# Sample attention scores on TensorE: the waits for two copies of transposed keys put ahead of both column tiles

## Chip, core and metric

The kernel runs on one core of a Trainium2 chip. The metric is the device time of one launch in microseconds (us). The engines are TensorE (PE for its matmuls, PEld for its weight loads), VectorE (DVE), ScalarE (ACT), GpSimd (POOL) and SyncE (SP, which issues transfers).

## What is computed

The program is one step of a two-layer decoder trunk for a prompt of 512 tokens and for 8 samples of 8 new tokens each, whose past of 4096 positions lies in paged caches. The part that matters here is the attention of one sample against cached keys, in the selection branch and in the window branch:

```python
def sel_block(args):
    q_b, i_b, t_b = args
    g = kvb[bi, gi, i_b].reshape(B, qb, NSA_KV, n_sel * SEL_BLOCK, 2, NSA_HD)
    ...
    s = jnp.einsum('bqghd,bqgkd->bqghk', q_b, g[..., 0, :]).astype(jnp.float32) * scale - slopes[None, None, :, :, None] * dd[:, :, :, None, :]
    pr = masked_softmax(s, (dd >= 0)[:, :, :, None, :])
    return jnp.einsum('bqghk,bqgkd->bqghd', pr.astype(g.dtype), g[..., 1, :])
```

Everything else (four feed-forward halves, the pooling and gating mixer, the compressed-block branch, the prompt's own attention) stands around it and is not touched.

## The kernel before

Each engine has one instruction stream written out by hand, and the streams meet only at semaphores (`wait_ge`, `then_inc`). The order of the work on an engine is the order in the source.

The samples are worked through one after the other. For sample `b`, `attend(b)` runs over 12 units `a`: the cached window (a = 0, WINC), the compressed blocks (a = 1), two small units of 8 new keys (a = 2, 3) and eight pieces of 512 keys of the paged cache (a = 4 to 11). The cached window and the eight pieces are the pieces in `CHUNK`, nine in a sample. Between two `attend` come the sample's compressions (`compress`). The first seven samples run in a hardware loop, the last is written out once more.

A piece goes through these steps. A transfer brings 128 rows with 4 keys and values each into a slot: for the window SP issues it, for the eight pieces POOL issues an indirect gather (L675) once `slc_free` says that the slot is free. `keys` (L1930) transposes the keys on TensorE (the matmuls carry L1773, the transposition helper): four transposes into PSUM bank 0 for the key heads 0 and 1 (gp = 0), four into bank 1 for the heads 2 and 3 (gp = 1). ACT copies bank 0 to `kTc[:, c % 2, 0, :]` and raises `t_act` (L858); DVE copies bank 1 to `kTc[:, c % 2, 1, :]` and raises `t_dve` (L1214). In the trace both copies read `big<-psum`, because `kTc` lies in the room named `big`.

`scores` (L1947) then multiplies queries and keys: for gp = 0 a matmul with 64 stationary columns into PSUM partitions 0 to 63, for gp = 1 one into partitions 64 to 127 of the same bank (L1966). These two are the piece's two column tiles, called the pair below. Each is an fp32 matmul of 512 moving columns and shows as two records, its two passes, each with its own weight load. The second tile raises `sc_ready`, and DVE's scale, mask and maximum (L1375) wait for that alone; nobody waits for the first tile by itself.

TensorE's order in `attend` is written out: for each `a` it issues `scores(a + 2)`, then `output(a)` (L2002, probabilities by values, after which it frees the slot at L2009), then `keys(a + 3)`, then `transposes(a + 1)` (L1981, of the probabilities). ACT's exponential is L870 and its copy of transposed probabilities L879. The big feed-forward matmuls of the kernel carry L1517.

Of the kernel before, what the change touches and what calls it, by code (L numbers as in the profile page):

```python
# [139 lines left out]
def bass_hybrid_trunk_step(nc, a, consts, cdram, outs):  # L140
# [6 lines left out]
    with ctx:  # L147
# [13 lines left out]
        def sem(name):  # L161
            return ctx.enter_context(nc.semaphore(name))
# [4 lines left out]
        def C(name):  # L167
            o, w = consts[name]
            return cst[:, o:o + w]
# [33 lines left out]
        def bank(z, n=512):  # L203
            return psum[:, z * 512:z * 512 + n]
# [174 lines left out]
        t_act = sem("t_act")  # L379
# [45 lines left out]
        R0 = 16 + 2 * TT  # L425
# [1081 lines left out]
        def _(pe):  # L1507
# [422 lines left out]
            def keys(b, o, a):  # L1930

                c = CHUNK[a]
                if a == WINC:
                    pe.wait_ge(win_full, b * 16 + (o * 16 + 16))
                else:
                    pe.wait_ge(slc_full[c % 4], b * 32 + 16 * ((c - 1) // 4 + 1))
                for gp in range(2):
                    t_round(b * (SR // 2) + (R0 // 2 + o * (SR // 2) + 16 + c), gp == 0,
                            [(bank(gp)[:, p * P:(p + 1) * P],
                              slc_slots[c % 4][:, p * ROW + gp * P:p * ROW + (gp + 1) * P]) for p in range(4)])  # L1940

            def attend(b):

                ub = b * SU
                hb_ = b * (SR // 2)

                def scores(a):  # L1947
                    if a > 1:
                        pe.wait_ge(soft, ub + (NU + a - 1))
                    for gp in range(2):  # L1950
                        if a == CMPU:
                            w, rhs = NB, kc[:, gp, :]
                            pe.wait_ge(cv_sb, b * 2 + 3)
                        elif a in CHUNK:
                            c = CHUNK[a]
                            w, rhs = 512, kTc[:, c % 2, gp, :]
                            pe.wait_ge(t_act, hb_ + (R0 // 2 + 16 + c + 1))
                            if gp == 1:
                                pe.wait_ge(t_dve, hb_ + (R0 // 2 + 16 + c + 1))
                        else:  # L1960
                            w, rhs = DT, kT[:, 0 if a == SLCN else 1, gp, bass.ds(b * DT + TP, DT)]
                        if a in (WINN, SLCN):
                            last = pe.matmul(bank(2 + a % 2)[:, 0:w], qb[:, gp, :], rhs, start=gp == 0, stop=gp == 1)
                        else:
                            rows = slice(gp * 64, (gp + 1) * 64)
                            last = pe.matmul(bank(2 + a % 2)[rows, 0:w], qb[:, gp, rows], rhs, start=True, stop=True)  # L1966
                    last.then_inc(sc_ready, 1)

                def parts(a):

                    if a == CMPU:
                        return [(P, 0, P), (NB - P, P, NB - P)]
                    if a in CHUNK:
                        return [(P, p * P, P) for p in range(4)]
                    return [(DT, 0, DT)]

                def transposes(a):
                    pe.wait_ge(p_norm if a == CMPU else p_ready, b + 1 if a == CMPU else ub + (NU + a + 1))
                    pe.wait_ge(pt_sb, ub + (NU + a - 1))
                    for j, (m, c0, w) in enumerate(parts(a)):  # L1980
                        last = pe.transpose(bank(4 + a % 2)[0:m, j * P:(j + 1) * P], sp3[:, a % 3, c0:c0 + w], ident)  # L1981
                    last.then_inc(ptp_ready, 1)

                def output(a):
                    pe.wait_ge(pt_sb, ub + (NU + a + 1))
                    pe.wait_ge(o_done, ub + (NU + a - 1))
                    if a == 1:
                        pe.wait_ge(imp_done, b + 1)
                    if a == WINN:
                        pe.wait_ge(vn_full, b * 32 + 32)  # L1990
                    for j, (m, c0, w) in enumerate(parts(a)):
                        if a == CMPU:
                            rhs = vc[0:m, j, :]
                        elif a in CHUNK:
                            rhs = slc_slots[CHUNK[a] % 4][:, j * ROW + 256:j * ROW + 512]
                        else:
                            rhs = vnew[0:DT, 0 if a == SLCN else 1, :]
                        if a in (WINN, SLCN):
                            last = pe.matmul(bank(6 + a % 2, 256), pts[0:m, a % 2, 0:P], rhs, start=True, stop=True)
                            continue  # L2000
                        for g in range(KV):
                            last = pe.matmul(bank(6 + a % 2, HD)[g * 32:(g + 1) * 32],  # L2002
                                             pts[0:m, a % 2, j * P + g * 32:j * P + (g + 1) * 32],
                                             rhs[:, g * HD:(g + 1) * HD],
                                             start=j == 0, stop=j == len(parts(a)) - 1)
                    last.then_inc(o_ready, 1)
                    if a in CHUNK:
                        pe.wait_ge(o_ready, ub + (NU + a + 1))
                        pe.sem_inc(slc_free, 1)  # L2009

                pe.wait_ge(q_set, b * 4 + 4)
                scores(0)
                scores(1)
                transposes(0)
                pe.wait_ge(cv_sb, b * 2 + 4)
                for a in range(SU):
                    if a + 2 < SU:
                        scores(a + 2)
                    output(a)
                    if a + 3 in CHUNK:  # L2020
                        keys(b, 0, a + 3)
                    if a + 1 < SU:
                        transposes(a + 1)
                    if a == 0:
                        pe.matmul(bank(7, NB), C("hsum"), sp3[:, CMPU % 3, 0:NB], start=True, stop=True)\
                            .then_inc(imp_ready, 1)
# [49 lines left out]
```

## Time and profile before

| what | us |
|---|---|
| median of 3 runs | 3688.27 |
| lowest and highest of them | 3683.37, 3706.64 |
| the profiled execution, its own time | 3694.29 |
| its span, first to last instruction | 3692.5 |
| eight `attend` stages together, in that span | 432.06 |
| PE busy in the span | 3374.9 |
| DVE, ACT, POOL busy in the span | 1195.9, 943.0, 922.8 |

The profile is of one execution. A row of the timeline gives the start from the begin of the span, the duration, the engine, the source line, the operation, what it writes and reads, the shape, how many instructions are merged in the row, and in brackets the engine's idle time before it with what ended it. Ends of matmuls are modelled. The granted clock (PEclk) is the share of full speed that TensorE's throttle granted, 1.00 or 0.50 at any moment, which are the levels of 2.4 and 1.2 GHz.

### The profile page before, as it was taken

What the parts mean: (1) busy time and instruction counts of PE and PEld (TensorE: products, weight loads), DVE (VectorE), ACT (ScalarE), POOL (GpSimd) and SP (SyncE); (2) the same over time, 40 slices, a digit from 0 to 9 for tenths busy, and PEclk for the clock granted to TensorE, in tenths of its full rate; (3) what the DMA queues carried; (4) which work ended last, traced back from release to release, by engine and by line L of the source; (5) the groups of instructions that cost most, each with busy time, mean ns of one, the idle gap of its engine ahead of it and who ended that gap; (6) DMA issues with size and microseconds to landing.
All of it is one profiled execution on the core that took longest, in us unless ns stands there. A gap on an engine that the chain in (4) does not pass through costs nothing.

```text
span 3692.5 us, 55302 instructions
## 1 busy us (share of the span) xinstructions
PE 3374.9 (91%) x22568; PEld 2823.2 (76%) x22568; DVE 1195.9 (32%) x2545; ACT 943.0 (26%) x1470; POOL 922.8 (25%) x416
## 2 busy tenths in 40 slices
PE   7999999799997999899899989889888988789997
PEld 7999866799997999789776655545545545589996
DVE  3211424421244211510366433433343343332125
ACT  2111210311223111221145433332332333131112
POOL 3333400433324333452100000101111110143433
PEclk9999999899998999999579989999999999899998
DMA  6232311223222232320400133523433342422320
GB/s 145 69 96 70 94 48 57 71 62 103 63 83 69 66 99 59 87 67 27 155 1 24 51 121 114 193 105 122 159 136 114 136 162 89 103 69 66 100 69 33
DMA packets 349481, 328.45 MB, mean 89 GB/s; under 512 B 47685, under 2 KB 328517, under 8 KB 331552
## 3 DMA queue, kind: packets, MB, share of 16 engines
q1 hardware_dynamic: 313560, 178.48, 17.3%
q0 software_dynamic: 21872, 142.00, 10.7%
q10 hardware_dynamic: 13920, 6.14, 0.7%
q8 instruction: 95, 1.56, 0.2%
q14 instruction: 34, 0.28, 0.0%
HBM read 320.36 MB, written 14.58 MB: 91 GB/s over the span
## 4 chain that ended last, share of the span: by engine, by line
PE 85%; DVE 6%; DMA 3%; ACT 3%; issue 3%; POOL 0%; ACTq 0%; DVEq 0%; SPq 0%; PEldq 0%; POOLq 0%
PE psum L1517 52%; PE psum L1902 12%; PE psum L1773 4%; PE psum L1828 3%; PE psum L1731 2%; PE psum L1966 2%; PE psum L1861 2%; PE psum L1839 2%; DMA ring<-in_cache_l_slc_kv,idx_cur 1%; DMA extra<-in_cache_l_slc_kv,idx_cur 1%; PE psum L2002 1%; PE psum L1511 1%; PE psum L1981 1%; DVE x_lo L1091 1%; DVE yT L1102 1%
## 5 line engine op out<-in xcount | busy, mean ns | idle before, releaser
L1517 PE MATMUL psum<-x_hi,w_sp 128*128 128x288 f32 x5888 | 1034.8, 297 | 81.9 <-DVE x_lo L1091 74.7
L578 POOL TENSOR_TENSOR w_sp<-ring,w_sp 128x2048 fp32r<-128x2048 f32 (+2 forms) x162 | 680.1, 4198 | 1294.0 <-ACT w_sp L732 1294.0
L1517 PEld LDWEIGHTS psum<-x_hi,w_sp 128*128 128x128 f32 x5888 | 874.7, 191 | 88.1 <-issue 67.0
L1517 PE MATMUL psum<-x_lo,w_sp 128*128 128x288 f32 x2944 | 633.9, 297 | 0.0
L1517 PE MATMUL psum<-h_hi,w_sp 128*128 128x288 f32 (+1 forms) x2816 | 500.7, 297 | 0.1
L1517 PEld LDWEIGHTS psum<-x_lo,w_sp 128*128 128x128 f32 x2944 | 479.0, 191 | 0.0
L1902 PE MATMUL psum<-x_room 128*128 128x510 f32 x1024 | 445.4, 593 | 10.4 <-ACT x_room L858 10.4
L1517 PEld LDWEIGHTS psum<-h_hi,w_sp 128*128 128x128 f32 (+1 forms) x2816 | 415.7, 188 | 10.7 <-issue 10.5
L732 ACT ACTIVATE w_sp<-ring 128x2048 fp32r<-128x2048 f32 (+1 forms) x162 | 275.5, 1701 | 443.6 <-PE psum L1517 405.1
L1902 PEld LDWEIGHTS psum<-x_room 128*128 128x128 f32 x1024 | 191.9, 190 | 245.1 <-issue 232.9
L1067 DVE TENSOR_TENSOR h_hi<-act_tmp,psum 128x576 f32 (+1 forms) x88 | 66.3, 754 | 852.6 <-ACT act_tmp L766 852.6
L1517 PE MATMUL psum<-h_lo,w_sp 128*128 128x288 f32 (+1 forms) x1408 | 300.6, 295 | 0.0
L766 ACT ACTIVATE act_tmp<-psum 128x576 f32<-128x576 f32 x88 | 57.4, 653 | 866.2 <-PE psum L1517 866.2
L1517 PEld LDWEIGHTS psum<-h_lo,w_sp 128*128 128x128 f32 (+1 forms) x1408 | 226.1, 188 | 0.0
L1030 DVE SCALAR_TENSOR_TENSOR yT<-yT,psum 128x576 f32<-128x576 f32 (+1 forms) x80 | 60.4, 754 | 508.4 <-PE psum L1517 508.4
L675 POOL DMA_INDIRECT ring<-in_cache_l_slc_kv,idx_cur x48 | 44.9, 936 | 596.8 <-PEq L2009 586.4
L1214 DVE COPY x_room<-psum 128x512 f32<-128x512 f32 (+1 forms) x136 | 90.8, 668 | 285.8 <-PE psum L1773 285.7
L858 ACT ACTIVATE x_room<-psum 128x512 f32<-128x512 f32 (+1 forms) x136 | 78.8, 579 | 353.9 <-PE psum L1773 353.8
L675 POOL DMA_INDIRECT ring<-in_cache_l_cmp_kv,idx_cur x32 | 31.1, 972 | 492.9 <-ACT w_room L910 249.4
L879 ACT ACTIVATE w_room<-psum 128x512 f32<-128x512 f32 (+4 forms) x220 | 105.2, 478 | 144.3 <-PE psum L1839 119.6
L1773 PEld LDWEIGHTS psum<-cst,w_room 128*128 128x128 f32 (+1 forms) x1088 | 124.8, 149 | 18.0 <-issue 17.8
L1773 PE MATMUL psum<-cst,w_room 128*128 128x128 f32 (+1 forms) x1088 | 130.4, 280 | 4.0 <-PE psum L2002 3.6
(270 smaller groups left out, 3687.4 us busy)
## 6 DMA issues: line engine op xcount, KB each, us to landing
ring<-in_w_ffn_in SPq DMA_DIRECT2D x168, 512.0 KB
ring<-in_w_ffn_out SPq DMA_DIRECT2D x32, 640.0 KB
ring<-in_w_ffn_out SPq DMA_DIRECT2D x32, 384.0 KB
ring<-in_w_ffn_out SPq DMA_DIRECT2D x32, 320.0 KB
ring<-in_cache_l_win_kv SPq DMA_DIRECT2D x8, 1024.0 KB, 5.4
out<-in_cache_l_win_kv SPq DMA_DIRECT2D x1, 8064.0 KB
ring<-in_w_in_even SPq DMA_DIRECT2D x6, 1024.0 KB
ring<-in_w_in_odd SPq DMA_DIRECT2D x6, 1024.0 KB
```

The source lines that it names most:

```text
L578: pool.tensor_tensor(w_sp[:, u % 2, 1, 0:w], ring[:, slot, 0:w], w_sp[:, u % 2, 0, 0:w].bitcast(F32), ALU.subtract).then_inc(lo_ready, 1)
L675: pool.indirect_dma_start(out=dst, out_offset=None, in_=rows, in_offset=bass.IndirectOffsetOnAxis(ap=idx_cur[:, q, bh:bh + 1], axis=0)).th ...
L732: act.activation(w_sp[:, U % 2, 0, 0:w], ring[:, slot, 0:w], ACT.Copy).then_inc(hi_ready, 1)
L858: act.activation(dst, src, ACT.Copy).then_inc(t_act, 1)
L879: act.activation(pts[0:rows, u, 0:w], bank(4 + u)[0:rows, 0:w], ACT.Copy).then_inc(pt_sb, 1)
L1214: return dve.tensor_copy(dst, src).then_inc(t_dve, 1)
L1517: last = pe.matmul(out[:, c], lhsT, rhs[:, c * TH:(c + 1) * TH], start=start, stop=stop)
L1731: last = pe.matmul(psum[:, o0 * 512 + i * 256:o0 * 512 + (i + 1) * 256], xs[:, k, t0:t0 + P], ws[:, k, :], start=k == 0 and j == 0, stop=k ...
L1773: last = pe.transpose(out, src, ident[0:src.shape[0], 0:src.shape[0]])
L1828: last = pe.matmul(bank(2 + n % 2, (i + 1) * P), qT[rows, gp * HPG + h, i * P:(i + 1) * P], kT[rows, r, gp, 0:(i + 1) * P], start=True, st ...
L1839: last = pe.transpose(bank(4 + n % 2)[:, j * P:(j + 1) * P], sp3[:, n % 3, j * P:(j + 1) * P], ident)
L1902: last = pe.matmul(bank(2 + 2 * v + gp, 2 * NB), w1c[:, v, r, st, :], xTc[:, st % 2, v, 2 * gp:2 * gp + 2, r:r + NB], start=st == 0 and r ...
```

## The change

In `scores`, for the nine pieces of a sample, both waits move ahead of the first tile. Before, the first tile waits for ACT's copy alone, and the second waits for ACT's copy once more and for DVE's. After it, the first tile waits for ACT's copy and for DVE's, and the second waits for nothing.

```diff
                         elif a in CHUNK:
                             c = CHUNK[a]
                             w, rhs = 512, kTc[:, c % 2, gp, :]
-                            pe.wait_ge(t_act, hb_ + (R0 // 2 + 16 + c + 1))
-                            if gp == 1:
+                            if gp == 0:
+                                pe.wait_ge(t_act, hb_ + (R0 // 2 + 16 + c + 1))
                                 pe.wait_ge(t_dve, hb_ + (R0 // 2 + 16 + c + 1))
```

## Rows read from the trace of the kernel before

**Rows 1.** The page: span, and the chain that ended last, by engine and line.

```profile
span 3692.5 us, 55302 instructions
...
PE 85%; DVE 6%; DMA 3%; ACT 3%; issue 3%; POOL 0%; ACTq 0%; DVEq 0%; SPq 0%; PEldq 0%; POOLq 0%
PE psum L1517 52%; PE psum L1902 12%; PE psum L1773 4%; PE psum L1828 3%; PE psum L1731 2%; PE psum L1966 2%; PE psum L1861 2%; PE psum L1839 2%; DMA ring<-in_cache_l_slc_kv,idx_cur 1%; DMA extra<-in_cache_l_slc_kv,idx_cur 1%; PE psum L2002 1%; PE psum L1511 1%; PE psum L1981 1%; DVE x_lo L1091 1%; DVE yT L1102 1%
```

**Rows 2.** Busy time by stretch: three of the eight attend stages, and the sum.

```profile
core 0: us, PE busy (x) PEld busy (x) DVE busy (x) ACT busy (x) POOL busy (x), PEclk, DMA share, GB/s
2169.46:2225.41 55.95, 42.71 (x463) 26.38 (x462) 24.71 (x84) 21.70 (x47) 8.78 (x10) 0.81 0.42 150
...
2696.04:2747.45 51.41, 37.44 (x463) 22.41 (x462) 24.50 (x84) 21.53 (x47) 8.72 (x10) 0.93 0.46 162
...
2956.76:3013.44 56.68, 40.36 (x463) 25.17 (x462) 24.69 (x84) 21.89 (x47) 8.98 (x10) 0.88 0.41 143
...
sum 432.06, PE 318.09 PEld 194.72 DVE 195.80 ACT 171.87 POOL 66.16; mean PE 39.76 PEld 24.34 DVE 24.47 ACT 21.48 POOL 8.27
```

**Rows 3.** The chain of waits from 2188 to 2210 us: start, us, what.

```profile
2191.02 1.48 PE psum L1966 x4
...
2194.02 5.82 DMA ring<-in_cache_l_slc_kv,idx_cur
...
2199.88 1.09 PE psum L1773 x8
```

**Rows 4.** The score line: records of the pieces; ns minimum, median, maximum.

```profile
L1966 PE MATMUL psum<-big x288: 592/614/1116, 2169.5 to 3137.3; 128*64 128x512 f32 x144
```

**Rows 5.** Timeline around one pair: both copies, its weight loads, its matmuls.

```profile
2190.29 0.58 ACT L858 ACTIVATE big<-psum 128x512 f32<-128x512 f32 x1
...
2190.62 0.69 DVE L1214 COPY big<-psum 128x512 f32<-128x512 f32 x1
2190.95 0.19 PEld L1966 LDWEIGHTS psum<-big 128*64 128x64 f32 x2 [0.17 <-ACT big L858]
2190.95 1.55 PE L1966 MATMUL psum<-big 128*64 128x512 f32 x4
...
2191.43 0.19 PEld L1966 LDWEIGHTS psum<-big 128*64 128x64 f32 x2 [0.29 <-issue]
```

**Rows 6.** Timeline: DVE's copy and the pair, for three more pairs.

```profile
2180.36 0.69 DVE L1214 COPY big<-psum 128x512 f32<-128x512 f32 x1 [0.50 <-PE psum L1773]
...
2180.78 2.36 PE L1966 MATMUL psum<-big 128*64 128x512 f32 x4 [0.24 <-ACT big L858]
...
2194.52 0.69 DVE L1214 COPY big<-psum 128x512 f32<-128x512 f32 x1 [0.77 <-PE psum L1773]
...
2195.09 1.31 PE L1966 MATMUL psum<-big 128*64 128x512 f32 x4 [0.17 <-ACT big L858]
...
3136.00 0.69 DVE L1214 COPY big<-psum 128x512 f32<-128x512 f32 x1 [0.77 <-PE psum L1773]
...
3136.66 1.22 PE L1966 MATMUL psum<-big 128*64 128x512 f32 x4 [0.26 <-ACT big L858]
```

**Rows 7.** Timeline: the window's pair, first and last of eight samples.

```profile
2169.46 1.08 PE L1966 MATMUL psum<-big 128*64 128x512 f32 x4
...
3090.20 1.08 PE L1966 MATMUL psum<-big 128*64 128x512 f32 x4
```

**Rows 8.** Timeline: pairs with DVE's copy done before ACT's, first and last.

```profile
2312.62 0.68 DVE L1214 COPY big<-psum 128x512 f32<-128x512 f32 x1
...
2313.00 0.57 ACT L858 ACTIVATE big<-psum 128x512 f32<-128x512 f32 x1
...
2313.62 1.15 PE L1966 MATMUL psum<-big 128*64 128x512 f32 x4 [1.45 <-ACT big L858]
...
2706.26 2.04 PE L1966 MATMUL psum<-big 128*64 128x512 f32 x4 [1.44 <-ACT big L858]
```

**Rows 9.** Waits of PE in the sample stages: total us, times, longest.

```profile
PE psum L1966 <- DVE big L1214: 3.6, 4, 1.1
```

## The prediction, made before the result was known

> **What bounds the kernel now.** I read the page first, then the busy times by stage, then the chain of waits inside one stage, and last the timeline of single pairs. The page says that the chain which ended last is TensorE for 85%, and that over half of it is the feed-forward line L1517, which the change does not touch; the score line L1966 holds 2% [rows 1]. The change acts only inside the eight attend stages, 432.06 us of a span of 3692.5 us, or 11.7% [rows 1, 2]. In such a stage TensorE is busy for 318.09 of 432.06 us; in the chain there the reader sees a pair of score tiles (1.48 us), a little later a gather of 5.82 us, and then the transposes of the keys that it brought [rows 3]. So two things set the length of a stage: the gathers, which start when a slot is freed, and the chain of copies and matmuls that leads to the freeing. The pair lies on the second, hence I count every delay of it in full.
>
> There are 288 records of 512 columns, four to a pair, so 72 pairs: nine in each of eight samples [rows 4]. They fall into three kinds.
>
> In 8 pairs, the cached window's, the keys were copied long before, and all four records take 1.08 us [rows 7]. This is what a pair costs when it waits for nothing, although the waits stand in its code.
>
> In 4 pairs DVE's copy is done before ACT's: 2312.62 + 0.68 = 2313.30 us against 2313.00 + 0.57 = 2313.57 us. The pair starts at 2313.62, 0.05 us behind ACT's copy, and takes 1.15 us [rows 8].
>
> In the other 60 DVE's copy ends last or so late that the second tile starts for it. The first tile starts behind ACT's copy, and the second pair of weight loads starts at 2191.43 us, which is 0.12 us behind the end of DVE's copy at 2190.62 + 0.69 = 2191.31 us [rows 5]. The pair ends at 2190.95 + 1.55 = 2192.50 us, 1.19 us behind that copy. The same difference comes out in the next pair (2195.09 + 1.31 - 2194.52 - 0.69 = 1.19 us) and in the last of the 60 (3136.66 + 1.22 - 3136.00 - 0.69 = 1.19 us), although these pairs last 1.55, 1.31 and 1.22 us [rows 5, 6]. That is the key reading: the pair's end hangs on DVE's copy, and how early the first tile began does not move it.
>
> **The change, part by part.** *The wait for DVE moves ahead of the first tile.* In the 60 pairs the first tile now starts where the second one starts today, 0.12 us behind DVE's copy; I take that value because the two waits for copies then stand ahead of one load, as they stand at the second tile now. From there the pair runs as one that waits for nothing, 1.08 us. Its end comes 0.12 + 1.08 = 1.20 us behind the copy instead of 1.19, a loss of 0.01 us, and 60 x 0.01 = +0.6 us. The lower bound of this price is a start as close behind the copy as the first tile has behind ACT's, 0.05 us [rows 8]: 0.05 + 1.08 - 1.19 = -0.06 us, 60 times -3.6 us. The upper bound is a pair whose tiles do not overlap as in rows 7; it is the second rival below. At half clock the shortest pair I see takes 2.04 us and still carries the step between the tiles [rows 8]; the first of the 60, at that level, ends at 2180.78 + 2.36 = 2183.14 us, and by the new order at 2180.36 + 0.69 + 0.12 + 2.04 = 2183.21 us [rows 6]: at most +0.07 us. A mean clock of 0.88, the middle of the stages [rows 2], means a quarter of the time at half speed, 15 pairs, +1.1 us. I take 0, since without that step the two ends would meet.
>
> *The waits between the tiles go.* In the 4 pairs of the second kind nothing is left between the tiles: 1.08 instead of 1.15 us, 4 x -0.07 = -0.3 us [rows 7, 8]. The 8 window pairs stay as they are. That the second tile no longer asks for ACT's copy again costs and gives nothing: that copy was already waited for ahead of the first tile.
>
> *What is queued behind the moved wait.* TensorE takes its queue in order, and what follows the pair is output(a), keys(a+3) and transposes(a+1). Before the change too all of these stood behind the wait for DVE, at the second tile. The only work newly held up is the first tile, about half a microsecond, and nobody waits for that one alone: DVE's softmax asks for the second. Nothing is moved past a transfer, and the gathers are issued from the same place. Where DVE's copy is very late (4 waits, 3.6 us in all [rows 9]) the first tile used to be finished long before; there too the end was DVE's copy plus the second tile, so the price is the same.
>
> *What is late next.* The first tile's head start was free work in idle time. Without it TensorE idles longer ahead of the pair: 2191.43 - 2190.95 = 0.48 us in rows 5, and 1.31 - 1.08 = 0.23 us by the lengths in rows 6; with their middle, 0.36 us, 60 pairs give some 22 us more idle time, beside 432.06 - 318.09 = 114 us now [rows 2]. It costs nothing by itself, but the granted clock may answer. Stages with a mean clock of 0.93 take 51.41 us and with 0.81 55.95 us: 4.54 us for 0.12 [rows 2]. Of that middle of 0.88, 0.12 of the clock is lost now; if this loss grew with idle time, by 22/114 = 0.19, it would be 0.023 more, 0.9 us a stage, 7 us in all. The long stretches in the chain are the gathers, 5.82 us [rows 3], more than ten times what is added to one gap, so I take less than half: +3 us. Both ends stay: 0, and each stage as slow as the slowest (8 x 56.68 - 432.06 = +21 us); should it go the other way, each as fast as the fastest (8 x 51.41 - 432.06 = -21 us) [rows 2].
>
> *The sum.* +0.6 - 0.3 + 3 = +3.3 us on the profiled execution's own 3694.3 us (span 3692.5, and 1.8 around it): 3697.6 us. That execution lies 6.0 us over the median of the runs, so against the median I expect 3688.3 + 3.3, rounded 3691.5 us, or +0.1%.
>
> **The rivals.** *The clock falls more often.* For it: stages of the same work differ by 5 us, with the clock [rows 2]. Against it: each added gap is under half a microsecond. With all stages at the slowest it is +21 us, 3709 us.
>
> *The tiles run one behind the other (the slower side).* If records of a pair could not overtake, the second tile's first pass would have to wait for the first tile's second, as it happens to fall in rows 5: 1.55 us. The end would come 0.12 + 1.55 = 1.67 us behind DVE's copy, 0.48 us later than today, or 0.55 us at a mean clock of 0.88. 60 x 0.55 = 33 us, with the clock's 3 us 3724 us, +1.0%; it decides from 0.61 us a pair on (1% is 36.9 us). Against it speak rows 6 and 7: 1.31, 1.22 and 1.08 us can't hold two tiles whose second begins with the first's second pass. The Trainium skill, "TensorE: Matmul & The Clock Gate", section "Part 2: What happens when you issue a matmul", states that only weight loads are pulled ahead and that matmuls stay in program order. By that rule the time would be this rival's 3724 us, by the rows it is 3691.5; the trace of before disagrees with the rule for two column tiles, so I give it little.
>
> *The wait is cheaper at the front.* The pair starts 0.05 us behind DVE's copy: -3.6 us instead of +0.6, 3687 us. For it: ACT's copy releases the first tile that fast [rows 8]; against it: two copies are waited for, not one.
>
> *The change does nothing that a clock can show.* With the clock term at 0 it is +0.3 us, 3688.6 us. I can't tell this from the forecast by the time alone.
>
> **How the numbers follow.** The forecast with the clock term anywhere from 0 to 7 us has a chance of 0.78 (the last rival lies inside); the clock falling more often 0.10; the cheaper wait, or a clock that gains, 0.08; tiles in a row 0.04. The range is 3677 to 3711 us: half of the clock's gain below (-10 us, -11 with part of the cheaper wait), nearly all of the clock's loss above; tiles in a row are left out, and so is a stage of the fastest kind eight times over. A measurement of this kernel can tell about 1% from no change, 36.9 us. Half of the tiles in a row passes it, and I add 0.01 for what I don't see: slower 0.03; faster, which would need more than the fastest clock gives, 0.01; within 1%, 0.96.
>
> **What the changed profile would show.** Right: the four records of nearly every pair in one run of 1.08 us (about 2.0 at half clock), starting some 0.12 us behind DVE's copy; DVE instead of ACT named as what ends the idle time ahead of L1966, and that idle time up by about 22 us; the pair's end still 1.2 us behind the copy. Wrong would be pairs of 1.5 us that start behind DVE's copy (tiles in a row), or attend stages that grow by over 2 us each with a lower granted clock.

## The result, and the profile after

The changed kernel takes 3722.0 us in the median of 18 runs (3707.5 to 3729.6), the kernel before 3701.1 us in 18 runs (3683.4 to 3713.0): a ratio of 1.0052 with a 95% interval of 1.0039 to 1.0064, some 19 us slower. A second set of runs of the changed kernel (e8 below) gave 1.0038, some 14 us. The median of the three runs of before that were known at the prediction, 3688.3 us, lay low in this spread.

The page of the changed kernel, its span and the chain that ended last by engine, which answers to [rows 1]:

```profile
span 3719.1 us, 55293 instructions
...
PE 86%; DVE 6%; DMA 3%; ACT 2%; issue 2%; ACTq 1%; POOL 0%; SPq 0%; DVEq 0%; PEldq 0%; POOLq 0%
```

Busy time by stretch in the changed kernel: the same three attend stages as in [rows 2] (the first, the fifth and the seventh sample), and the sum of all eight. Columns: stretch, its length, busy us and instructions of PE, PEld, DVE, ACT and POOL, granted clock, DMA share, GB/s.

```profile
2170.76:2230.64 59.88, 44.61 (x463) 27.69 (x462) 24.75 (x84) 21.86 (x47) 8.81 (x10) 0.74 0.40 141
...
2707.66:2762.71 55.05, 39.60 (x463) 23.89 (x462) 24.60 (x84) 21.70 (x47) 8.78 (x10) 0.84 0.43 152
...
2973.72:3033.12 59.40, 39.36 (x463) 24.49 (x462) 24.76 (x84) 22.16 (x47) 8.64 (x10) 0.86 0.40 141
sum 448.18, PE 319.34 PEld 195.23 DVE 196.02 ACT 172.74 POOL 66.06; mean PE 39.92 PEld 24.40 DVE 24.50 ACT 21.59 POOL 8.26
```

The stages grew from 432.06 to 448.18 us, 16.1 us. The other engines did the same work in the same time (DVE 195.80 to 196.02 us); the clock of the fifth stage fell from 0.93 to 0.84 and its length rose from 51.41 to 55.05 us. The spans differ by 26.6 us. Of the 10.5 us that do not lie in the stages, 8.2 lie behind them, in the last feed-forward part; the change does not touch that part, and the last section shows that its pace differs from run to run of the same kernel.

A pair of the changed kernel at full clock, on the timeline: DVE's copy, the weight loads, the matmuls.

```profile
2611.80 0.69 DVE L1214 COPY big<-psum 128x512 f32<-128x512 f32 x1 [0.77 <-PE psum L1773]
2612.61 0.23 PEld L1966 LDWEIGHTS psum<-big 128*64 128x64 f32 x4 [0.65 <-ACT big L858]
2612.64 1.08 PE L1966 MATMUL psum<-big 128*64 128x512 f32 x4 [0.44 <-DVE big L1214]
```

The four records are one run of 1.08 us, as foreseen, where [rows 5, 6] had 1.55, 1.31 and 1.22 us. The load starts 0.12 us behind DVE's copy (2612.49 us), the first matmul 0.15 us, and the pair ends 1.23 us behind it instead of 1.19. All 34 pairs of this trace that hang on DVE's copy and run at full clock throughout take 1.08 us.

Now the idle time. The groups of instructions by line have one row for the pieces' pairs in the sample stages: records, busy us and mean ns, idle us before them and what ended it. First the kernel before:

```profile
L1966 PE MATMUL psum<-big 128*64 128x512 f32 x288 | 110.5, 701 | 14.9 <-ACT big L858 10.3 <-DVE big L1214 3.6
```

and the changed kernel:

```profile
L1966 PE MATMUL psum<-big 128*64 128x512 f32 x288 | 97.9, 759 | 32.5 <-DVE big L1214 23.4 <-ACT big L858 8.7
```

TensorE idles 17.6 us more ahead of the pairs and is busy 12.6 us less in them, since the tiles now overlap in full. Yet the mean record grew from 701 to 759 ns: more of them ran at half clock (96 of the 288 begin there, before 70). Where, the stretches between the pairs of the fourth sample tell. Each goes from the start of one pair to the start of the next (a = 4 to 5, 5 to 6, 6 to 7, 7 to 8, and 8 to 10). The kernel before:

```profile
2576.65:2581.88 5.23, 5.23 (x15) 2.54 (x15) 3.82 (x15) 0.70 (x2) 0.00 (x0) 0.50 0.96 362
2581.88:2586.66 4.78, 4.35 (x20) 2.17 (x19) 3.55 (x12) 2.50 (x7) 0.00 (x0) 0.84 0.24 101
2586.66:2590.64 3.98, 3.48 (x48) 2.16 (x48) 1.76 (x6) 1.99 (x5) 0.93 (x1) 1.00 0.00 0
2590.64:2596.61 5.97, 3.35 (x48) 2.17 (x48) 1.45 (x6) 1.97 (x4) 0.94 (x1) 1.00 0.74 248
2596.61:2606.82 10.21, 6.99 (x97) 4.34 (x96) 3.37 (x11) 4.01 (x8) 1.87 (x2) 1.00 0.58 209
```

and the changed kernel:

```profile
2585.01:2590.90 5.89, 5.23 (x15) 2.50 (x16) 4.55 (x16) 0.70 (x2) 0.00 (x0) 0.50 0.98 389
2590.90:2596.80 5.90, 5.87 (x19) 3.25 (x19) 3.05 (x11) 2.57 (x6) 0.00 (x0) 0.50 0.05 19
2596.80:2601.54 4.74, 3.97 (x49) 2.11 (x49) 1.69 (x5) 2.31 (x5) 0.94 (x1) 0.82 0.00 0
2601.54:2608.70 7.16, 4.48 (x48) 3.13 (x49) 1.68 (x5) 1.70 (x4) 0.94 (x1) 0.76 0.80 283
2608.70:2618.91 10.21, 6.36 (x96) 4.03 (x97) 3.37 (x10) 4.41 (x9) 1.87 (x2) 1.00 0.50 174
```

The last stretch, at full clock, takes 10.21 us in both. The loss, 23.69 - 19.96 = 3.73 us in this sample, lies in the four stretches before it. Both kernels enter them at half clock; the one before comes back to full in the second stretch, the changed one in the third, and it falls once more in the fourth. The clock did not fall oftener on the whole: over the eight stages the clock records of either trace hold 22 low stretches, but their mean length grew from 5.1 to 7.4 us. The second traces (e7, e8) have 22 of 5.7 us and 19 of 9.0 us.

What stood at the point where they part, the pair a = 5 of this sample? In the kernel before (DVE's copy, pair):

```profile
2581.78 0.69 DVE L1214 COPY big<-psum 128x512 f32<-128x512 f32 x1 [0.87 <-PE psum L1773]
...
2581.88 2.19 PE L1966 MATMUL psum<-big 128*64 128x512 f32 x4
```

In the changed kernel:

```profile
2590.07 0.69 DVE L1214 COPY big<-psum 128x512 f32<-128x512 f32 x1 [0.80 <-PE psum L1773]
...
2590.90 1.97 PE L1966 MATMUL psum<-big 128*64 128x512 f32 x4 [0.66 <-DVE big L1214]
```

Before, TensorE had no gap here that the trace counts: the first tile ran while DVE copied. After the change 0.66 us of idle time stand ahead of the pair, and the pair runs to its end at half clock.

The other samples agree. Among the pairs a = 5 that start at half clock, all 9 without a counted gap (both traces of the kernel before, and e2 below) saw the clock come back before their end, and none of the 20 with a gap of 0.66 us (both traces of the changed kernel, and e1).

### The profile page after: what moved, and what is told of

Its sections match the earlier page's. It is cut to its first block, busy times and chain, and to the rows that moved or that the text cites. A ratio compares the mean times of both kernels' runs of the same rounds, so it can differ in the third digit from the quotient of the medians.

```text
span 3719.1 us, 55293 instructions
## 1 busy us (share of the span) xinstructions
PE 3384.2 (91%) x22568; PEld 2832.3 (76%) x22568; DVE 1198.0 (32%) x2545; ACT 944.1 (25%) x1470; POOL 923.9 (25%) x416
## 4 chain that ended last, share of the span: by engine, by line
PE 86%; DVE 6%; DMA 3%; ACT 2%; issue 2%; ACTq 1%; POOL 0%; SPq 0%; DVEq 0%; PEldq 0%; POOLq 0%
PE psum L1517 52%; PE psum L1902 12%; PE psum L1773 5%; PE psum L1828 3%; PE psum L1731 2%; DMA ring<-in_cache_l_slc_kv,idx_cur 2%; PE psum L1966 2%; PE psum L1861 2%; PE psum L1839 2%; PE psum L2002 1%; PE psum L1511 1%; PE psum L1981 1%; DVE yT L1102 1%; DVE x_lo L1091 1%; DVE stat L1099 1%
## 5 line engine op out<-in xcount | busy, mean ns | idle before, releaser
L1517 PE MATMUL psum<-x_hi,w_sp 128*128 128x288 f32 x5888 | 1039.8, 298 | 82.8 <-DVE x_lo L1091 74.7
L1517 PEld LDWEIGHTS psum<-x_hi,w_sp 128*128 128x128 f32 x5888 | 878.5, 191 | 88.9 <-issue 67.8
L1517 PE MATMUL psum<-x_lo,w_sp 128*128 128x288 f32 x2944 | 636.4, 298 | 0.0
L1517 PE MATMUL psum<-h_hi,w_sp 128*128 128x288 f32 (+1 forms) x2816 | 501.9, 298 | 0.0
L1517 PEld LDWEIGHTS psum<-x_lo,w_sp 128*128 128x128 f32 x2944 | 480.4, 191 | 0.0
L1902 PE MATMUL psum<-x_room 128*128 128x510 f32 x1024 | 445.4, 593 | 10.5 <-ACT x_room L858 10.5
L1517 PEld LDWEIGHTS psum<-h_hi,w_sp 128*128 128x128 f32 (+1 forms) x2816 | 416.6, 188 | 10.5 <-issue 10.1
L1517 PE MATMUL psum<-h_lo,w_sp 128*128 128x288 f32 (+1 forms) x1408 | 301.1, 295 | 0.0
L1517 PEld LDWEIGHTS psum<-h_lo,w_sp 128*128 128x128 f32 (+1 forms) x1408 | 226.4, 188 | 0.0
```

What stands on the lines that cost most here:

```text
L1517: last = pe.matmul(out[:, c], lhsT, rhs[:, c * TH:(c + 1) * TH], start=start, stop=stop)
L1902: last = pe.matmul(bank(2 + 2 * v + gp, 2 * NB), w1c[:, v, r, st, :], xTc[:, st % 2, v, 2 * gp:2 * gp + 2, r:r + NB], start=st == 0 and r ...
```

## Experiments

The theory after this reading, called the clock theory: the first tile's head start was the work that let the clock come back at the start of a stage; the loss is half-clock time, not the later end of each pair. The rival, the pair theory: each of the 60 pairs that hang on DVE's copy pays the same, 16 us / 60 = 0.27 us (16 us is what the stages grew by), through the chain to the next gather.

All results in one table. The half-clock time is 2 x (1 - granted clock) x length, summed over the eight stages, of the one profiled run; a profiled run can lie up to 14 us from its kernel's median (e3). The ratio is to the kernel before on the same chip, with its 95% interval.

| kernel | median us | ratio | attend us | at half clock us |
|---|---|---|---|---|
| before, first trace | 3701.1 | 1 | 432.1 | 101 |
| changed, first trace | 3722.0 | 1.0052 (1.0039 to 1.0064) | 448.2 | 150 |
| e7: before again | 3705.2 | 1.0023 (1.0002 to 1.0043) | 439.8 | 119 |
| e8: changed again | 3722.7 | 1.0038 (1.0023 to 1.0052) | 450.0 | 162 |
| e1: moved wait at a = 0, 4, 5, 6 | 3723.1 | 1.0055 (1.0040 to 1.0070) | 455.4 | 182 |
| e2: moved wait at a = 7 to 11 | 3708.7 | 1.0010 (0.9991 to 1.0030) | 434.1 | 95 |
| e3: changed, a stand-in in the gap | 3711.1 | 1.0016 (0.9997 to 1.0035) | 444.8 | 119 |
| e4: changed, DVE's wait written first | 3698.3 | 0.9989 (0.9972 to 1.0006) | 433.9 | 117 |
| e9: that order at a = 5, 6 alone | 3708.0 | 1.0017 (0.9993 to 1.0041) | 440.4 | 154 |
| e5: before, filled | 3684.5 | 0.9963 (0.9943 to 0.9983) | 410.9 | 9 |
| e6: changed, filled | 3687.7 | 0.9974 (0.9953 to 0.9995) | 420.0 | 30 |
| e10: DVE's wait first, filled | 3689.6 | 0.9953 (0.9932 to 0.9974) | 415.7 | 25 |

**The kernels themselves, once more (e7, e8).**

> The kernel before itself, unchanged, for a second trace. Ratio 1.000 within the interval. The trace tells two things: whether the attend stages again sum to some 432 us with some 100 us at half clock, and whether the last feed-forward stage again runs at 130.0 ns a matmul, or at 133.3 ns as in the traces of the changed kernel; if it changes from run to run, the 8 us that lie behind the attend stages in the first pair of traces are no effect of the change.

> The changed kernel itself, for a second trace, as the kernel before was run again (its second trace had 439.8 us in the attend stages, its first 432.1). Clock theory: the attend stages sum to 445 us or more, the half-clock time in them is 140 us or more, and the pairs again start 0.15 us behind DVE's copy; ratio 1.004 to 1.0065. If the stages came down to 435 us, the difference between the first two traces would be chance.

The sums of the eight stages, kernel before and then changed kernel, second traces:

```profile
sum 439.77, PE 325.89 PEld 200.33 DVE 196.57 ACT 172.79 POOL 66.04; mean PE 40.74 PEld 25.04 DVE 24.57 ACT 21.60 POOL 8.25
```

```profile
sum 449.97, PE 324.68 PEld 198.68 DVE 196.19 ACT 172.66 POOL 66.42; mean PE 40.58 PEld 24.84 DVE 24.52 ACT 21.58 POOL 8.30
```

One kernel's stages differ by up to 8 us from run to run, and unchanged code came out at 1.0023, so a ratio of this kind is not to be read closer than some 0.25%. The ratio of e8, 1.0038, lies just under the 1.004 to 1.0065 that was expected. The difference holds: with the means of two traces each, 449.1 - 435.9 = 13.2 us.

**Which pairs lose (e1, e2).** The branch of the changed kernel is taken for some pieces alone. This is the edit of e1; e2 has `a >= 7` in its first line:

```diff
-                            if gp == 0:
+                            if a <= 6:
+                                if gp == 0:
+                                    pe.wait_ge(t_act, hb_ + (R0 // 2 + 16 + c + 1))
+                                    pe.wait_ge(t_dve, hb_ + (R0 // 2 + 16 + c + 1))
+                            else:
                                 pe.wait_ge(t_act, hb_ + (R0 // 2 + 16 + c + 1))
-                                pe.wait_ge(t_dve, hb_ + (R0 // 2 + 16 + c + 1))
+                                if gp == 1:
+                                    pe.wait_ge(t_dve, hb_ + (R0 // 2 + 16 + c + 1))
```

> The moved wait is kept only for the cached window and the first three pieces of a sample (a = 4, 5, 6), 24 of the 72 pairs; the others wait as in the kernel before. Clock theory: the loss arises where TensorE runs at half clock at the start of an attend stage and, with a longer gap ahead of each pair, stays there; so nearly all of it, 12 to 18 us over the kernel before (ratio 1.003 to 1.005), comes from these pairs. Pair theory: every pair pays the same 0.27 us (16 us over 60 pairs), of which the 20 pairs here that wait for DVE pay 20 x 0.27 = 5 us (ratio 1.0015).

> The opposite half: the moved wait is kept only for the pieces a = 7 to 11, 40 of the 72 pairs; the cached window and a = 4, 5, 6 wait as in the kernel before. Clock theory: here the clock is at full speed most of the time and a gap of 0.44 us ahead of a pair does not bring it down; 40 x 0.03 us of direct loss and little else, 1 to 5 us (ratio 1.000 to 1.0015). Pair theory: 40 x 0.27 = 11 us (ratio 1.003).

The sums of the stages, e1 and then e2:

```profile
sum 455.43, PE 341.12 PEld 208.53 DVE 196.12 ACT 173.00 POOL 66.21; mean PE 42.64 PEld 26.07 DVE 24.52 ACT 21.62 POOL 8.28
```

```profile
sum 434.10, PE 305.61 PEld 188.46 DVE 196.13 ACT 172.28 POOL 66.23; mean PE 38.20 PEld 23.56 DVE 24.52 ACT 21.54 POOL 8.28
```

The first pieces carry the whole loss (1.0055, a little over the 1.003 to 1.005 that the clock theory gave; the interval begins at 1.0040, far over the 1.0015 of the pair theory); the 40 later pairs, two thirds of those that hang on DVE, cost nothing that can be told (1.0010). In its trace 37 of e2's 40 moved pairs start at full clock; in e1's, 20 of the 24 at a = 4, 5, 6 start at half. An equal price for every pair does not fit this. The two halves differ in their place in the stage too; e5 and e6 below hold the clock up to tell that apart.

**Work in the gap (e3).**

```diff
                                 pe.wait_ge(t_act, hb_ + (R0 // 2 + 16 + c + 1))
+                                if a > 1:
+                                    pe.matmul(bank(2 + a % 2)[0:64, 0:256], qb[:, 0, 0:64], kTc[:, c % 2, 0, 0:256],
+                                              start=True, stop=True)
                                 pe.wait_ge(t_dve, hb_ + (R0 // 2 + 16 + c + 1))
```

> The changed kernel, with a matmul added between the two waits of each piece but the cached window: the first tile on the first 256 of its 512 columns, as soon as ACT's copy is done, its result overwritten by the tile itself. Both tiles still start only behind DVE's copy. Clock theory: TensorE works in the gap again, the stages return to about the half-clock time of the kernel before (100 us in all instead of 150), and the time to within 0 to 6 us of the kernel before (ratio 0.999 to 1.002). Pair theory: the pair starts no earlier than in the changed kernel, or later by what is left of the added matmul, so the loss stays at 19 us or grows (ratio 1.005 or more).

The ratio is 1.0016, so most of the loss seems gone. The run changed more than was meant: in its trace the tiles start 0.06 us behind DVE's copy and not 0.15, as in e4 below, where that wait comes first. Yet the pairs do not end earlier. At full clock they end 1.22 us behind the copy in the mean of 46, as in the changed kernel; at half clock 2.6 us (6 pairs) against 2.12, where the added matmul still runs inside the pair. By the pair theory nothing was to be gained. This run alone does not decide: its interval reaches to 1.0035, clear of the first ratio of the changed kernel (from 1.0039) but not of the second (from 1.0023).

**0.09 us of the gap (e4, e9).** The two waits in the other order, at all pieces (e4) or at a = 5 and 6 alone (e9):

```diff
                             if gp == 0:
-                                pe.wait_ge(t_act, hb_ + (R0 // 2 + 16 + c + 1))
                                 pe.wait_ge(t_dve, hb_ + (R0 // 2 + 16 + c + 1))
+                                pe.wait_ge(t_act, hb_ + (R0 // 2 + 16 + c + 1))
```

> The changed kernel with its two waits in the other order, DVE's copy first and then ACT's. Both theories take it that the wait written first is the one that sits on the weight load, as at the second tile before, so that the pair starts 0.05 us behind DVE's copy instead of 0.12, 60 x 0.07 = 4 us. Pair theory: the time falls by these 4 us and no more (ratio 1.004). Clock theory: 4 us at least; if the gap ahead of the pairs at half clock is just at the edge, more than that (ratio 1.000 to 1.004). If the order does nothing, the ratio stays at 1.005.

> The changed kernel, with the order of the two waits swapped (DVE's copy first) at the pieces a = 5 and 6 alone, 16 of the 72 pairs. With the swap at all pieces a pair started 0.06 us behind DVE's copy instead of 0.15. Pair theory: 16 x 0.09 = 1.4 us less than the changed kernel, ratio 1.0048. Clock theory: these are the pairs at which the clock came back in the kernel before and not in the changed one; the shorter gap lets it come back, and most of the loss goes, 6 to 18 us, ratio 1.000 to 1.0035.

The pair a = 5 of the fifth sample in e4 (DVE's copy, pair), to lay beside that of the changed kernel above:

```profile
2705.28 0.69 DVE L1214 COPY big<-psum 128x512 f32<-128x512 f32 x1 [0.87 <-PE psum L1773]
...
2706.03 1.61 PE L1966 MATMUL psum<-big 128*64 128x512 f32 x4 [0.57 <-DVE big L1214]
```

The pair starts 0.06 us behind DVE's copy, not 0.15; the gap ahead of it is 0.57 us instead of 0.66, and the clock rises inside the pair (1.61 us instead of 1.97). Over the traces of e4 and e9, 13 pairs a = 5 start at half clock behind a gap of 0.57 us; in 10 of them the clock rises before the pair ends, where none of the 20 behind 0.66 us did. By the pair theory 60 x 0.09 = 5.4 us had to come back. The ratio went from 1.0052 (or 1.0038, e8) to 0.9989, some 18 to 23 us: the whole loss, and more than either theory had forecast (1.000 at best).

With the order changed at 16 pairs alone, worth 1.4 us of their own, 1.0017 was measured. That is below the 1.0048 of the pair theory when it is counted from 1.0052, but counted from e8's 1.0038 the pair theory gives 1.0034, inside the interval; e9 leans towards the clock theory and does not decide. In its trace the clock came back inside the pair a = 5 in five of the eight samples. It has as much half-clock time as the changed kernel's (154 us), but shorter stages (440.4 us), so the sum of that time is not all; that it matters at which pieces the time falls is likely and not shown.

**The clock held up (e5, e6, e10).** Matmuls that only occupy TensorE, their results overwritten, in the kernel before (e5), in the changed one (e6), and in that of e4 (e10):

```diff
+                def filler(dst, n):
+                    for _ in range(n):
+                        pe.matmul(dst, ident, C("negd"), start=True, stop=True)
...
                         pe.wait_ge(soft, ub + (NU + a - 1))
+                    if a in (4, 5):
+                        filler(bank(2 + a % 2), 1)
...
                 scores(1)
+                filler(bank(0), 2)
                 transposes(0)
...
+                    if a + 3 in (8, 10):
+                        filler(bank(0), 2)
                     if a + 3 in CHUNK:
                         keys(b, 0, a + 3)
```

> The kernel before, with matmuls added that only occupy TensorE and whose results are overwritten: two of 512 columns ahead of the stage's first transposes of probabilities, one ahead of the waits of the pairs a = 4 and 5, two ahead of the transposes of keys for a = 8 and 10, where TensorE waits for gathers by some 2.6 us. Clock theory: the granted clock stays up for more of the stage (half-clock time from 100 us to under 60), and the stages get shorter by up to a third of that, 10 to 15 us, less what the added matmuls delay; ratio 0.995 to 1.002. Pair theory: the clock is not what matters; the added matmuls can only delay, ratio 1.000 to 1.005.

> The changed kernel with the same added matmuls as the run on the kernel before. Clock theory: with the clock kept up the moved wait has little left to lose; this kernel stands within 0 to 6 us of the filled kernel before (60 x 0.03 us direct, and some half-clock time that is left). Pair theory: the 16 to 19 us between the two kernels stay, filled or not.

> The changed kernel with its waits in the other order (DVE's copy first) and with the added matmuls of the two filled runs. Each pair should end 0.06 + 1.08 = 1.14 us behind DVE's copy instead of 1.19 in the kernel before, 60 x 0.05 = 3 us better than the filled kernel before: ratio 0.994 to 0.997 by both theories, faster than both kernels. Clock theory alone: half-clock time in the attend stages under 30 us, as in the filled runs.

The fifth attend stage and the sum of e5, and then those of e6:

```profile
2685.37:2736.37 51.00, 43.28 (x479) 24.23 (x478) 24.61 (x84) 21.75 (x47) 8.74 (x10) 0.98 0.48 167
...
sum 410.92, PE 343.76 PEld 192.07 DVE 195.59 ACT 172.56 POOL 66.00; mean PE 42.97 PEld 24.01 DVE 24.45 ACT 21.57 POOL 8.25
```

```profile
2694.82:2745.70 50.88, 39.60 (x479) 22.64 (x478) 24.60 (x84) 21.73 (x47) 8.79 (x10) 1.00 0.46 163
...
sum 420.03, PE 329.66 PEld 189.64 DVE 195.76 ACT 172.58 POOL 66.32; mean PE 41.21 PEld 23.70 DVE 24.47 ACT 21.57 POOL 8.29
```

With the clock near full, the changed stage is as short as the other (50.88 and 51.00 us), and the medians of the two kernels are 3687.7 - 3684.5 = 3.2 us apart instead of 14 to 21 (resampling the 12 runs of each gives -3 to 9); 60 x 0.035 = 2.1 us is the later end of the pairs. The sums of the stages are 9.1 us apart, because the fill holds less well in the changed kernel: its trace keeps 30 us at half clock, the other 9. Where the clock never falls there is no difference: the fifth and sixth stage of e6 take 50.88 and 50.65 us, the second and fourth of e5 50.77 and 50.71. So at full clock the moved waits cost nothing more that can be told, at the first pieces too. More work on TensorE made both kernels faster, e5 by 0.37%. The best ratio, 0.9953, belongs to e10, but the intervals of e5, e6 and e10 overlap; which of them is best is not settled.

## Why the prediction was wrong

**The pair: right, but for 0.03 us.** One run of 1.08 us, its end on DVE's copy, nobody else held up: as worked out. The end came 1.23 us behind the copy, not 1.20, since the first matmul starts 0.03 us behind its load where TensorE was idle (2612.61 and 2612.64 us), and I had put it at the load. Over the whole trace the pairs at full clock end 1.224 us behind the copy, before 1.189: 0.035 us each, 60 x 0.035 = 2.1 us in place of 0.6; e6 against e5 (3.2 us) doesn't contradict it.

**The idle time: right.** 17.6 us more ahead of the pairs, DVE named as its end for 23.4 us; 22 us were foreseen.

**Tiles in a row: did not happen.** The second tile runs beside the first, 1.08 us for both. This rival's 3724 us lie 2 us from the measured median; that is chance, and the time alone would have spoken for the wrong mechanism. The Trainium skill, "TensorE: Matmul & The Clock Gate", section "Part 2: What happens when you issue a matmul", keeps matmuls in program order; for two column tiles this trace disagrees, by the 1.08 us against the 1.55 us that a pair takes when the second tile starts with the first's second pass.

**What is late next: this step failed.** The clock term was set at +3 us, from 0 to 7; it is about 11, by two traces of each kernel (13.2 us more in the stages, less 2.1). I spread the added idle time evenly over the clock's loss of the whole stage, and cut it by half because a gap of 0.4 us is short beside a gather of 5.82 us. The runs show that the total does not count, but where the gap stands: e2 has the gaps mostly at full clock and loses nothing that can be told, e1 has them mostly at half clock and loses all, with the clock held up the loss goes (e5, e6), and 0.09 us less of gap gives it all back (e4). What the runs showed in the step's place is that the low stretches grow longer, from 5.1 to 7.4 us in the mean. I looked for gaps that bring the clock down, and did not ask what lets it come back up.

**The rivals.** "The clock falls more often" gave +21 us over the base, and 14 to 19 were measured; its price was near, its time of 3709 us was not, because the base was low, and its story was half right: the low stretches were as many as before and longer. It had a chance of 0.10. "The wait is cheaper at the front" came true in e4, with the other order of the waits, and was worth far more than the 3.6 us that it had as a direct price.

**The range.** It was laid around 3688.3 us, the median of three runs, though one of the three had taken 3706.6 and the profiled execution 3694.3. Over 18 runs the kernel before has 3701.1 us. Of the 30.5 us by which the forecast missed, 12.8 are this base: laid around 3701.1 us, the same range would have ended at 3724 us and held the result. Of the other 17.7 us, the stages show about 10 (13.2 less the 3.3 that was forecast); no trace places the rest. Within 1% was right.

## What to carry to other kernels

Work that an engine does early, in time that would be idle, can pay through the clock alone. Before taking such a head start away, look at the granted clock of the very stretch, and above all at stretches that start at half clock: here a gap of 0.66 us there kept the stage slow, and one of 0.44 us at full clock cost nothing that could be told. Where TensorE waits between short bursts, matmuls that only keep it busy are worth a trial; here they gave 0.4%. When two waits stand ahead of one instruction, try both orders; here the better one had the wait that comes last written first.

## What the runs showed of the hardware that was not expected

**The order of two waits is worth 0.09 us on TensorE's queue.** The pair starts 0.15 us behind DVE's copy when that wait is written second (the changed kernel), 0.06 us when it is written first (e4). Why is not shown.

**A tenth of a microsecond of gap went with the clock's return.** At half clock a gap of 0.66 us ahead of the pair a = 5 left it there in 20 of 20 cases; with one of 0.57 us (e4, e9) the clock rose inside the pair in 10 of 13; without a counted gap in 9 of 9. What else decides in the three is open. The Trainium skill ("TensorE: Matmul & The Clock Gate", section "HAM oscillation — how this bites in real kernels") lays losses of this kind to waits for transfers; the traces have those too (some 48 us of TensorE's idle time in either kernel ends on a gather), but the difference between these kernels came from waits for a copy.

**A feed-forward part runs at one of two paces.** In three of the twelve traces, one of the four feed-forward parts ran its matmuls of 288 columns every 130.0 ns, all others every 133.3 ns, at the same granted clock. Records of line L1517 in 200 us of the last part, kernel before (first trace) and then the changed one:

```profile
3300.00:3500.00 200.00, 200.00 (x1541) 200.00 (x1540) 1.00 0.31 85
```

```profile
3300.00:3500.00 200.00, 200.00 (x1503) 200.00 (x1502) 1.00 0.31 84
```

These are 1541 against 1503 matmuls. In the first trace of before it was the last part, in e1 the third, in e4 the second; in the second trace of before none. It is worth some 8 us a part (what lies behind the stages took 549.1 us in that trace and 557.3 in the changed kernel's), and it accounts for most of what the stages leave of the difference between the first two spans. What picks the pace is open.
